# Scores of the cached window keys in four column groups, and four steps of a decoder layer in another order

## The edit

The four products of sw were added up in 32 rows of one bank. Now block c writes its own 32 rows, c * 32 and on, so that a bank holds four partial results, which are copied with all 128 partitions; wT multiplies each 128 x 128 block of SW with a 0/1 matrix of 128 x 32, which turns it and adds the four parts. All of sw0 comes ahead of sw1. ScalarE's and VectorE's splits of pt1 move from before page 0 to after page 2, and that of wo2 from after page 3 to after page 4. The unit sB moves behind the scores S6 and S7, sA into the middle of wo0. On ScalarE one more split comes ahead of the root of sA, and the split of pg3 comes ahead of the root of the last norm.

```diff
--- before.py
+++ after.py
@@ -109,7 +109,7 @@
               7: ["mB1"], 8: ["T4"], 9: ["S5"], 11: ["den1", "oB"], 12: ["T5"]}
 for i in range(NPG):
     UNITS += [f"pa{i}", f"pb{i}"] + PAGE_STEPS.get(i, [])
-UNITS += ["pan", "pbn", "sB", "S6", "S7", "woB0", "mT0", "mB0", "oAl", "T6", "den0", "T7", "oAT", "sA", "wo0", "wo1", "fT0", "g0", "fT1", "u0"]
+UNITS += ["pan", "pbn", "S6", "S7", "sB", "woB0", "mT0", "mB0", "oAl", "T6", "den0", "T7", "oAT", "wo0", "sA", "wo1", "fT0", "g0", "fT1", "u0"]
 for n in range(1, len(FF)):
     UNITS += [f"g{n}", f"u{n}", f"hT{n - 1}"]
 UNITS += [f"hT{len(FF) - 1}", "pT0", "pp0", "pT1", "pp1", "pg0", "pg1"]
@@ -240,7 +240,7 @@
         ST = sb("ST", [P, NA + NB, HQ])
         o_sw = room(2 * 5 * H * 16)
         rt = at("rt", [P, 2, 5 * H * 16], o_sw)
-        SW = at("SW", [HQ, NW * P], o_sw)
+        SW = at("SW", [P, NW * P], o_sw)
         es4 = at("es4", [P, 2, 4, HQ], o_sw)
         OnA = at("OnA", [P, KVL], o_sw + 256 * 4)
         oAT = at("oAT", [P, KC, HQ], o_sw + 512 * 4)
@@ -640,7 +640,7 @@
             next_hi()
             for i, n in enumerate((512, NW * P - 512)):
                 wait_full(act, f"sw{i}")
-                act.activation(SW[:, i * 512:i * 512 + n], B(f"sw{i}")[0:HQ, 0:n], ACT.Copy).then_inc(free[bank(f"sw{i}")], 1)
+                act.activation(SW[:, i * 512:i * 512 + n], B(f"sw{i}")[:, 0:n], ACT.Copy).then_inc(free[bank(f"sw{i}")], 1)
             turned(3)
             wait_full(act, "qa")
             act.activation(wkHi[:, :, 512:], B("qa")[:, 0:KC * HQ].rearrange("p (c n) -> p c n", c=KC), ACT.Copy).then_inc(qa_hi, 1)
@@ -649,7 +649,6 @@
                 wait_full(act, f"rp{j}")
                 act.activation(ST[:, 0:NPG, :].rearrange("p (g j) n -> p j g n", j=4)[:, j], B(f"rp{j}")[:, 0:P].rearrange("p (g n) -> p g n", n=HQ),
                                ACT.Copy).then_inc(free[bank(f"rp{j}")], 1)
-            next_hi()
 
             def page(i):
 
@@ -685,7 +684,7 @@
                 for hd in [int(u[2:]) for u in PAGE_STEPS.get(i, []) if u[:2] == "KT"]:
                     wait_full(act, f"KT{hd}")
                     act.activation(KTA[0:QK, hd, :], B(f"KT{hd}")[0:QK, :], ACT.Copy).then_inc(free[bank(f"KT{hd}")], 1)
-                if i in (3, 9):
+                if i in (2, 4, 9):
                     next_hi()
                 if i == 6:
                     exp(4)
@@ -720,8 +719,8 @@
             out_hi(2, 0)
             act.activation(OnB[:, 0:HP * RQ], LONG_A[:, 0:HP * RQ], ACT.Square).then_inc(o_sq, 1)
             next_hi()
+            next_hi()
             out_root("sA", 0)
-            next_hi()
             next_hi()
             half_hi("fT0", fT, fHi, 0)
             half_hi("fT1", fT, fHi, 1)
@@ -984,18 +983,15 @@
             wait_evacuated(pe, "qx")
             for i in range(2):
                 begin(f"sw{i}")
-            for c in range(HP):
-                name = f"ck{c // 2}"
-                wait_piece(pe, name)
-                for i, n in enumerate((512, NW * P - 512)):
+            for i in range(2):
+                wait_piece(pe, f"ck{i}")
+            for i, n in enumerate((512, NW * P - 512)):
+                for c in range(HP):
                     off = c % 2 * NW * P + i * 512
-                    ins = mm(B(f"sw{i}")[0:HQ, 0:n], qX[:, HP + c, :], ring[:, slot(name), off:off + n], start=(c == 0), stop=(c == HP - 1))
-                    if c == HP - 1 and i == 0:
-                        end("sw0", ins)
-                if c == HP - 1:
-                    end("sw1", ins)
-                elif c % 2:
-                    ins.then_inc(used, 1)
+                    ins = mm(B(f"sw{i}")[c * HQ:(c + 1) * HQ, 0:n], qX[:, HP + c, :], ring[:, slot(f"ck{c // 2}"), off:off + n], start=True, stop=True)
+                    if i == 1 and c == 1:
+                        ins.then_inc(used, 1)
+                end(f"sw{i}", ins)
             turned(3)
 
             wait_piece(pe, "wkt")
@@ -1121,7 +1117,7 @@
                         wait_evacuated(pe, f"sw{z}")
                     b = begin("wT")
                     for t in range(NW):
-                        ins = turn(b[:, t * HQ:(t + 1) * HQ], SW[:, t * P:(t + 1) * P])
+                        ins = mm(b[:, t * HQ:(t + 1) * HQ], SW[:, t * P:(t + 1) * P], cols(C_DH, HQ), start=True, stop=True)
                     end("wT", ins)
                     keys_turned(2)
                 if i in (2, 3):
@@ -1157,12 +1153,12 @@
                         ins = mm(LONG_B[:, c * RQ + OWN:(c + 1) * RQ], OnB[:, c * P:(c + 1) * P], cols(C_SQ, NQ), start=True, stop=True)
                     ins.then_inc(full[7], 1)
             page(NPG)
-            out_squares("sB", 1)
 
             for hd in range(4, H):
                 wait_evacuated(pe, f"KT{hd}")
             scores(6)
             scores(7)
+            out_squares("sB", 1)
 
             def projected(dst, rows, z, first):
 
@@ -1204,13 +1200,14 @@
                                  start=(c == 0), stop=(c == KC - 1))
             ins.then_inc(full[6], 1)
             projected(LONG_B, (6,), 1, 4)
-            out_squares("sA", 2)
             projected(LONG_B, (7,), 1, 4).then_inc(full[7], 1)
 
 
             pe.wait_ge(f_lo, 2)
             begin("wo0")
-            end("wo0", projected(B("wo0"), (0, 1, 2, 3), 0, 0))
+            projected(B("wo0"), (0, 1), 0, 0)
+            out_squares("sA", 2)
+            end("wo0", projected(B("wo0"), (2, 3), 0, 0))
             begin("wo1")
             projected(B("wo1"), (0, 1), 1, 0)
             wait_evacuated(pe, "wo0")
@@ -1598,7 +1595,6 @@
                 link(v.tensor_tensor(ST[:, g, :], ST[:, g, :], SA[:, g, :], ALU.add))
 
             v.wait_ge(sums, len(SUMS))
-            next_lo()
             for i in range(NPG):
                 page_sum(i)
                 if i == 1:
@@ -1609,7 +1605,7 @@
                 if i == 5:
                     diagonal(1)
                     masked(4)
-                if i in (3, 10):
+                if i in (2, 4, 10):
                     next_lo()
                 if i == 6:
                     probs(4)
```

## What the kernel has to compute

```python
def rmsnorm(x, g):
    xf = x.astype(jnp.float32)
    y = xf * lax.rsqrt(jnp.mean(xf * xf, axis=-1, keepdims=True) + EPS)
    return (y * g.astype(jnp.float32)).astype(x.dtype)
...
def project_mixers(h, pos, lw):
    lead = h.shape[:-1]
    a = rmsnorm(h, lw['g_attn'])
    cq, ckv, kr, qs, ks, vs = jnp.split(a @ lw['w_in'], SPLIT_POINTS, axis=-1)
...
def dilated_sample(q, k_new, v_new, k_buf, v_buf):
    DS = q.shape[1]
    L = k_buf.shape[1]
    K = jnp.concatenate([k_buf.astype(k_new.dtype), k_new], axis=1)
    V = jnp.concatenate([v_buf.astype(v_new.dtype), v_new], axis=1)
    outs, lses = [], []
    for window, d in DILATIONS:
        steps = window // d
        idx = L + jnp.arange(DS)[:, None] - d * jnp.arange(steps + 1)[None, :]
...
        s = jnp.einsum('bqhd,bqnhd->bhqn', q, kg).astype(jnp.float32) * (HD_B ** -0.5)
...
        outs.append(jnp.einsum('bhqn,bqnhd->bqhd', p.astype(vg.dtype), vg))
...
def layer_tail(h, o_a, o_b, p_l, lw):
    lead = h.shape[:-1]
    mixed = jnp.concatenate([rmsnorm(o_a, lw['g_oa']),
                             rmsnorm(o_b.reshape(*lead, B_WIDTH), lw['g_ob'])], axis=-1)
    h = h + mixed @ lw['w_o']
    f = rmsnorm(h, lw['g_ffn'])
    h = h + (jax.nn.silu(f @ lw['w_gate']) * (f @ lw['w_up'])) @ lw['w_down']
    gate = jax.nn.sigmoid(rmsnorm(h, lw['g_ple']) @ lw['w_ple_gate'] + lw['b_ple_gate'])
    return h + gate * (p_l @ lw['w_ple_proj'])
```

## The kernel as it stood

| | |
|---|---|
| time, median of 3 runs | 344.62 us (344.16 to 345.49) |
| time of the profiled execution | 343.54 us |
| its span on the slowest core | 341.7 us (all cores: 331.8 to 341.7) |
| mean granted clock of TensorE, core 3 | 0.973 |
| PE busy | 308.8 us, 90% |
| DVE busy | 219.2 us, 64% |
| ACT busy | 210.5 us, 62% |
| bytes moved | 83.88 MB, mean 245 GB/s |

### Profiler output for the unedited kernel

The page is one execution under the profiler, slowest core; times in us unless marked ns, Lnnn a source line. Parts: engine busy times, 40 slices in busy tenths (PEclk is TensorE's granted clock), DMA queues, the critical chain, the costliest instruction groups (busy, mean ns, idle before and its releaser), DMA issues.

```text
span 341.7 us, 4470 instructions; the slowest of 8 cores (331.8 to 341.7 us)
## 1 busy us (share of the span) xinstructions
PE 308.8 (90%) x1759; PEld 217.1 (64%) x1759; DVE 219.2 (64%) x252; ACT 210.5 (62%) x304; POOL 43.2 (13%) x54
## 2 busy tenths in 40 slices
PE   0899999999999999959999998999999999999850
PEld 0778799888886344749869555555665686556420
DVE  1650459940787546424875696679989888995760
ACT  3648589133885558547665757299666958962910
POOL 0000320000022444323543101000000000000000
PEclk9999999999999999998999996999999999999995
DMA  6999994998994215792878749399999999999992
GB/s 165 320 327 271 299 318 184 184 173 250 246 308 170 61 48 200 181 267 94 301 253 290 232 156 304 143 310 310 353 333 346 343 340 337 343 347 241 161 205 105
DMA packets 14805, 83.88 MB, mean 245 GB/s; under 512 B 2487, under 2 KB 2500, under 8 KB 7232
## 3 DMA queue, kind: packets, MB, share of 16 engines
q1 hardware_dynamic: 12528, 78.14, 74.6%
q0 software_dynamic: 1968, 5.16, 5.3%
q10 hardware_dynamic: 288, 0.28, 0.6%
HBM read 82.95 MB, written 9.01 MB: 269 GB/s over the span
## 4 chain that ended last, share of the span: by engine, by line
PE 68%; DMA 9%; DVE 8%; SPq 5%; ACT 4%; issue 3%; POOL 1%; DVEq 0%; ACTq 0%
PE ps L804 16%; PE ps L806 15%; PE ps L805 15%; DMA ring<-in_wst 6%; PE ps L935 4%; PE ps L794 4%; PE ps L1040 3%; DMA ring<-in_pgt,pidx 2%; PE ps L1042 2%; PE ps L1041 2%; DVE ringLo L1338 2%; PE ps L992 2%; ACT ringHi L486 1%; PE ps L903 1%; PE ps L906 1%
## 5 line engine op out<-in xcount | busy, mean ns | idle before, releaser
L1338 DVE TENSOR_TENSOR ringLo<-ring,ringHi 128x2048 fp32r<-128x2048 f32 (+2 forms) x27 | 58.2, 2159 | 31.3 <-ACT ringHi L486 31.3
L486 ACT ACTIVATE ringHi<-ring 128x2048 fp32r<-128x2048 f32 (+2 forms) x27 | 48.7, 1808 | 22.2 <-PE ps L806 9.3
L804 PE MATMUL ps<-ringHi,xHi 128*128 128x512 f32 (+2 forms) x144 | 52.7, 366 | 10.7 <-DVE ringLo L1367 9.5
L805 PE MATMUL ps<-ringHi,xLo 128*128 128x512 f32 (+2 forms) x144 | 52.1, 362 | 0.0
L806 PE MATMUL ps<-ringLo,xHi 128*128 128x512 f32 (+2 forms) x144 | 51.9, 360 | 0.0
L804 PEld LDWEIGHTS ps<-ringHi,xHi 128*128 128x128 f32 x144 | 27.4, 190 | 15.6 <-DVE ringLo L1367 9.5
L1338 DVE TENSOR_TENSOR ringLo<-ring,moreHi 128x2048 fp32r<-128x2048 f32 x12 | 27.4, 2286 | 4.7 <-ACT moreHi L486 4.7
L806 PEld LDWEIGHTS ps<-ringLo,xHi 128*128 128x128 f32 x144 | 27.5, 191 | 4.0
L805 PEld LDWEIGHTS ps<-ringHi,xLo 128*128 128x128 f32 x144 | 27.5, 191 | 3.8
L806 PE MATMUL ps<-ringLo,fHi 128*68 128x512 f32 (+1 forms) x68 | 25.8, 380 | 0.0
L1338 DVE TENSOR_TENSOR moreLo<-more,ringHi 128x2048 fp32r<-128x2048 f32 x10 | 22.6, 2286 | 4.1 <-ACT ringHi L486 4.1
(11 more groups left out here) (324 smaller groups left out, 612.7 us busy)
## 6 DMA issues: line engine op xcount, KB each, us to landing
ring<-in_wst SPq DMA_DIRECT2D x34, 1024.0 KB, 11.7
more<-in_wst SPq DMA_DIRECT2D x14, 1024.0 KB, 10.8
out_o_ck<-in_ck SPq DMA_DIRECT2D x4, 1022.0 KB
out_o_cv<-in_cv SPq DMA_DIRECT2D x4, 1022.0 KB
ring<-in_wst SPq DMA_DIRECT2D x5, 768.0 KB, 6.3
xt<-in_xtok SPq DMA_DIRECT2D x4, 512.0 KB, 20.4
xRaw<-in_xT SPq DMA_DIRECT2D x3, 640.0 KB, 12.9
ring<-in_wst SPq DMA_DIRECT2D x2, 896.0 KB, 8.2
```

The costliest lines, as they stand in the source:

```text
L486: act.activation(high(name, 0, n), raw(name, 0, n), ACT.Copy).then_inc(w_hi, 1)
L804: mm(out, hi, wpart(name, 0, c0, n), start=first, stop=False)
L805: mm(out, lo, wpart(name, 0, c0, n), start=False, stop=False)
L1338: v.tensor_tensor(low(name, 0, n), raw(name, 0, n), high(name, 0, n).bitcast(F32), ALU.subtract).then_inc(w_lo, 1)
```

## On the chip

New time over old: 0.9895, so faster.

The changed kernel takes 340.89 us (median of 6 runs, 339.86 to 341.78) against 344.18 us for the kernel before on the same chip: 3.3 us less, ratio 0.9895 with a 95% interval of 0.9871 to 0.9918. The forecast was 336.5 us, 8.2 us less. The profiled execution took 341.05 us.

A forecast was written before the change was run, and what follows sets the result against it. Around 133 to 152 us a chain, not TensorE's arithmetic, was taken as the bound. The terms 5 + 1.2 + 1 + 1 = 8.2 us less gave 336.5 us, range 332.5 to 341.5 us.

The forecast's parts named there:

- the split of pg3: Ahead of the last norm's root: its high part, 1.81 us, and a table load move forward; up to 2.6 us, counted 1.
- the column groups: Scores sw over four groups: about 2.5 us instead of 5.50, 3.0 less, of which TensorE gets about 1.9 us before T3.
- the end of the pages: Column groups, later pt1 split and wT together: about 5.5 us on TensorE's path, 5 kept as ScalarE splits amid pages.
- the sums of squares: sB and sA move behind other matmuls: their waits of 0.8 and 1.4 us were counted as a 1.2 us gain.
- a better clock: Whole kernel: fewer pauses of TensorE may keep its granted clock up for longer, counted as 1 us.
- the step that failed: Last product: up to 2.6 us gain, counted 1 us because the cache copies and the store of y still drain there.
- a stall of TensorE on the evacuation of page 0: ScalarE's pt1 split ahead of the pages leaves TensorE without banks for 4.2 us; splitting after page 2 removes this.
- The other side: Feed-forward weights cannot come sooner, sums of squares delay the residual by a table load: 346.5 us; slower given 0.02.

## Review

### Why the forecast had the direction right and the size wrong

The measured outcome is 344.18 to 340.89 us, a gain of 3.3 us where 8.2 were forecast. Its main cause: the reorderings bring the last half of the output y forward by 5.5 us on the slowest core, from 333.4 to 327.9 us, and of this 3.1 us are lost behind y, where four copies of the cached window values into the output, about 1 MB each, still drain and hold the end. With those four copies left out of both kernels the times are 340.87 and 333.28 us, a gain of 7.6 us. A second loss lies ahead of y, in the column groups: with the scores sw and their transposes wT put back as they were and all else changed the kernel took 337.92 us, 3.0 us less than the changed one.

In the prediction's terms, on the slowest core of the profiled executions: 5 us were forecast up to the end of the pages and 2.8 came; 1.2 us for the sums of squares and 1 us for a better clock, and 1.3 came; 1 us for the split of pg3, and 1.5 came. Behind y, for which the sum had no term, 3.1 us went. That leaves 2.4 us of the span.

**The end of the kernel: the step that failed.** The prediction allowed for the copies only in one term, where it cut 2.6 us for the last product to 1 us. It should have asked of the whole lead whether the end can follow. The store of y and the common end behind it took 8.1 us before, 11.3 us now, and without the copies 3.4 and 2.9 us. The page before had the sign of it: the DMA engines were full in the last slices, and the span ended over 8 us behind the last arithmetic. The SyncE queue issues the copies behind the piece pg3 and y's store behind the copies, and GpSimd waits for the copies' landing at the end of its program. On all eight cores of both kernels the span ended 4.2 us behind the landing of the last copy; without the copies it ended 0.4 us behind the landing of y. The Trainium skill, in "DMA: Bandwidth & Descriptors", section "Queues, rings and completion order", says that on each DMA engine the descriptors of one issuer's queue are taken in ring order; the trace agrees in that the same store is waited for 7.0 us behind the copies and 2.7 us without them.

The copies did start earlier with the rest, at 294.15 us (core 7) instead of 299.48 (core 3), but from their issue to the end of the span it now takes 42.1 to 45.1 us by core, where it took 39.3 to 42.2 us. The rates point to the pairs of neighbouring cores. From 324 to 330 us core 7 of the kernel before moved 268 GB/s beside core 6, which was nearly through with 84 GB/s; in the changed kernel the two moved 160 and 174 GB/s. The change brings the two cores of a pair level, with their copies issued 0.3 to 1.4 us apart where it was 3.7 to 7.0 us, so that the late one no longer has the rate to itself. That this is what makes the drain longer is read from the rates; no run changed it alone.

**The pages: stall gone, as said, but the column groups took from it.** The prediction had 4.2 us for a stall of TensorE on the evacuation of page 0. The stall went, and with the order of the splits alone the last page's matmuls began at 186.9 us on the slowest core instead of 191.2. It had 1.3 us more for the column groups: 1.9 us for the shorter scores sw, less 0.6 us for their transposes wT. There the groups cost 2.1 us: the last page's matmuls began at 188.4 us with them (186.4 to 188.4 by core) and at 186.3 us without them (183.7 to 186.3). Three things were missed:
- Behind the short sw TensorE waits 2.0 to 2.8 us for the probabilities that the next unit, T3, turns, and its granted clock is then 0.50, 1.2 GHz, on all eight cores for some 7 to 10 us. On core 7 it takes 5.2 us from T3 to page 0 for 4.4; page 0 takes 2.9 us for 1.6, and the two key transposes behind it 1.9 us for 1.0. That is 3.0 us. Other cores lost more: from T3 to wT the eight cores took 11.3 to 13.0 us, and a core that had the long sw and kept the full clock took 8.5 us.
- wT as full matmuls takes 1.64 us for 0.6, 1.0 us more; 0.6 was forecast.
- The low part of the weight piece wo2, moved behind page 4, holds up VectorE's maximum, a new wait of 1.5 us. It stands alike when only the splits are moved.

These add up to more than was lost, since the kernel before had a low clock of its own behind the stall: 0.50 for 6.8 us from 152 us on, on the two cores that ended their pages last.

**The column groups do what was said of them, and it was of no use.** sw fell from 6.20 us busy to 1.71, 4.5 us less, more than the 3.0 us that the window values let one expect. The Trainium skill, in "TensorE: Matmul & The Clock Gate", section "Part 3: Packing small matmuls — row/col tiling", says that matmuls in different tiles of the array run at the same time, and the trace agrees, 3.6 times. But T3 waits for VectorE anyway, and once ScalarE no longer waits for pt1 ahead of page 0, an earlier pt1 brings nothing.

**The slowest core.** The prediction was made on core 3, whose stall was 4.2 us; by core it was 1.9 to 4.8 us, and the last page's matmuls began between 184.9 and 191.2 us. In two other executions of kernels with that order the longest stall was 5.7 and 7.2 us. The time is that of the slowest core, and the change brings the cores together: 186.4 to 188.4 us. Early cores became later by up to 2.6 us, late ones earlier by up to 4.2.

**The sums of squares: a little under the forecast.** The prediction gave 1.2 us for two waits and 1 us for a better clock. From the last page to the first transposed half of the residual six of the eight cores took 25.7 to 27.3 us before, and all eight take 24.4 to 24.5 us now: 1.3 us less on the slowest core, up to 2.9 on the others. The low clock between 203 and 214 us, which these six had, is gone from all; with this part alone changed it was gone as well, and the stretch took 24.4 us on all eight. The better clock stayed in this stretch: over the whole span the slowest core's mean granted clock was 0.973 before and is 0.974 now, as a new low stretch came behind sw. Up to here the slowest core had 4.1 us of lead. With this part alone the kernel took 340.65 against 343.14 us, and with the order of the splits alone 340.64 us. The two gains add up to 5.0 us by these medians and to 6.3 by the ratios (0.9919 and 0.9899); the two together with the split of pg3 gave 6.2 and 5.5 us (337.92 against 344.11 us, ratio 0.9841). Whether they simply add up cannot be told from this.

**The split of pg3: near the forecast.** The prediction had up to 2.6 us on the last product and counted 1. From the last transposed half of the residual to the last half of y all cores took 16.3 us before; now seven take 14.8 to 14.9 us and core 7 takes 16.0. That brings the lead to 5.5 us. On core 7 the order helped little: pg3 landed 21.7 us behind its issue and ScalarE waited 2.15 us for it, as its chain of waits shows (start us, us):

```profile
293.78 21.74 DMA ring<-in_wst
315.54 1.93 ACT moreHi L486
317.49 2.30 DVE ringLo L1335
```

**The other side did not come.** The prediction's way to a slower kernel was that the feed-forward weights could not come sooner. They did: from the first transposed half of the residual to the last it took 99.5 to 100.0 us before and 99.5 to 99.6 us now, and that stretch began on the slowest core at 212.8 us instead of 216.9.

What stays open is why the clock falls on all cores behind the short sw. It is not the wait for the probabilities alone: with T3 moved behind the product qa, the next unit, that wait was 0 to 0.9 us, and the clock still fell on all eight cores, though for a shorter time on most, while with the long sw five of eight cores kept it. Between sw and page 0 TensorE has only small matmuls and short waits; whether those suffice was not tried. The kernel with T3 so moved took 339.31 us, 1.6 us less than the changed one, and the intervals of the two overlap. Open too is what two neighbouring cores share while they copy, and what takes the 4.2 us behind the last copy.

### What to carry to other kernels

Before adding up gains upstream, look at what runs at the end without TensorE: copies that the end waits for set a floor, and whoever gains upstream should start them earlier (not tried here); leaving them out of both kernels once shows what a change is worth. When a product gets shorter, ask what its successor waits for next, and what the clock does when the dense stretch becomes a sparse one. On several cores, read the wait that a change removes on every core, as the slowest sets the time, and look at what its neighbour moves at the end: a late core may be fast there only because the other is through.

### What the runs showed of the hardware

- The eight f32 matmuls of sw, with 128 x 32 weights, took 1.71 us over four column groups and 6.20 us in one.
- The granted clock fell to 0.50 where no single wait of TensorE was above 1.2 us, in a stretch of small matmuls, and the matmuls of the pages then took 0.43 us instead of 0.29.
- The same four copies of 1 MB per core, issued some 5 us sooner on the late cores, took 42.1 to 45.1 us to the end of the span once the cores were level, and 39.3 to 42.2 us before.
- While all cores copied, from 312 to 327 us in the changed kernel, each moved 154 to 160 GB/s; beside a neighbour that was nearly through (84 GB/s) a core moved 268, from 324 to 330 us in the kernel before.
- The span ended 4.2 us behind the landing of the last copy on all eight cores of both kernels, and 0.4 us behind the landing of y where the copies were left out.
